# MoBA's queries and keys as one 512-column matmul for the high weights, with the result's halves added by ScalarE and VectorE

### What is the reference?

```python
for l in range(DEPTH):                      # 2
    h = rmsnorm(x, norm_mix)
    q_a, k_a, v_a, q_b, k_b, v_b, z, xbc, dt_raw = split_cols(h @ w_in, IN_SIZES)
    # q_a 512 columns, k_a and v_a 128 each (with RoPE); q_b, k_b, v_b 512 each; z 1024; xbc 1536; dt 16
    y_a, y_b, y_c = swa(q_a, k_a, v_a), moba(q_b, k_b, v_b), ssd(z, xbc, dt_raw)
    merged = sum_i sigmoid(h @ w_gate_i + b_i) * (y_i @ w_br_i)
    x = x + merged @ w_mix_out
    x = x + cross_attention(rmsnorm(x), rmsnorm(mem))
    x = x + square(relu(rmsnorm(x) @ w_up)) @ w_down
return rmsnorm(x, final_norm)
```

### What does the change do?

The four qkb units of a layer take the form of kx and qx. In place of three 256-column matmuls for each k tile (high weights with high activations, high weights with low activations, low weights with high activations), one 512-column matmul multiplies the high weights with both halves of the activations, and one 256-column matmul adds the low weights' product to the first half of the result. So a unit has 32 matmuls in place of 48, its result is 512 columns for each 128 rows, and a unit takes two PSUM banks in place of one. ScalarE copies the second half of each bank to `qkT_b` (two copies of 256 columns in place of one of 512), and VectorE then adds the first half and frees the bank. The banks go round by the order of opening, so other units get other banks too: in each layer's head

```diff
-BOTH_HALVES = ("kx", "qx")
+BOTH_HALVES = ("qkb", "kx", "qx")
...
-        half_out = Signal(sem("half_out"), 8)
+        half_out = Signal(sem("half_out"), 12)
...
                 act.wait_ge(*unit_done.at(l, u + 1))
-                if kind == "qkb":
-                    out_of_bank(l, (u, 0), qkT_b[:, 2 * j:2 * j + 2, :], two(bank((u, 0))))
-                elif kind in BOTH_HALVES:
-                    dst = k_xT if kind == "kx" else q_xT
+                if kind in BOTH_HALVES:
+                    dst = {"qkb": qkT_b, "kx": k_xT, "qx": q_xT}[kind]
                     for m in range(2):
                         ins = act.activation(dst[:, 2 * j + m, :], bank((u, m))[:, SEQ:2 * SEQ], ACT.Copy)
                     ins.then_inc(half_out.sem, 1)
...
-                    wait_read(pe, l, [(first_of("qkb", i), 0) for i in range(4)] + [unit_bank(U_VB, t) for t in range(TT)])
+                    wait_read(pe, l, [(first_of("qkb", i), m) for i in range(4) for m in range(2)] + [unit_bank(U_VB, t) for t in range(TT)])
...
                 if kind in BOTH_HALVES:
-                    dst = k_xT if kind == "kx" else q_xT
+                    dst = {"qkb": qkT_b, "kx": k_xT, "qx": q_xT}[kind]
                     dve.wait_ge(*half_out.at(l, half_count(u)))
                     for m in range(2):
                         dve.tensor_tensor(dst[:, 2 * j + m, :], dst[:, 2 * j + m, :], bank((u, m))[:, 0:SEQ],
                                           ALU.add).then_inc(free((u, m)), 1)
                     return
-                if not w["last"] or kind in ("qkb", "vb", "down"):
+                if not w["last"] or kind in ("vb", "down"):
                     return
```

### Where does the old version spend its time?

How to read it: one execution, slowest core, us unless ns; L and a number is a source line. 1 busy time by engine, 2 the same in 40 slices (tenths; PEclk the granted TensorE clock), 3 DMA queues, 4 the chain that set the end, 5 groups by cost and what they waited for, 6 DMA issues and landing times.

```text
span 1155.8 us, 16019 instructions
## 1 busy us (share of the span) xinstructions
PE 1144.4 (99%) x6307; PEld 973.7 (84%) x6307; DVE 789.1 (68%) x1209; ACT 602.2 (52%) x910; POOL 53.8 (5%) x93
## 2 busy tenths in 40 slices
PE   8999999999999999999999999999999999999997
PEld 7988888888888888888889888888888888888886
DVE  7977867977655485665578788669776546666565
ACT  5666655544544454444356666564545444544443
POOL 1000002200000000000000000132000000000000
PEclk9999999999999999999999999999999999999999
DMA  7844455575545365556457443665655443666660
GB/s 230 270 147 136 157 175 198 174 247 176 168 153 167 109 214 187 182 183 202 161 150 236 146 147 120 234 204 171 219 180 162 147 161 124 214 185 196 198 200 37
DMA packets 141703, 204.27 MB, mean 177 GB/s; under 512 B 7349, under 2 KB 79293, under 8 KB 141629
## 3 DMA queue, kind: packets, MB, share of 16 engines
q1 hardware_dynamic: 138596, 198.51, 52.6%
q10 hardware_dynamic: 3032, 4.75, 1.3%
HBM read 202.16 MB, written 1.08 MB: 176 GB/s over the span
## 4 chain that ended last, share of the span: by engine, by line
PE 97%; DVE 1%; ACT 1%; DMA 0%; issue 0%; POOL 0%; POOLq 0%; SPq 0%; ACTq 0%
PE psum L1220 17%; PE psum L1221 17%; PE psum L1223 17%; PE psum L1180 10%; PE psum L1181 5%; PE psum L1190 5%; PE psum L1202 3%; PE psum L1203 3%; PE psum L1204 3%; PE psum L1191 3%; PE psum L1245 1%; PE psum L1403 1%; PE psum L1472 1%; PE psum L1449 1%; PE psum L1390 1%; PE psum L1422 1%
## 5 line engine op out<-in xcount | busy, mean ns | idle before, releaser
L1580 DVE TENSOR_TENSOR w_lo<-raw,w_hi 128x2048 fp32r<-128x2048 f32 (+1 forms) x182 | 407.6, 2244 | 176.9 <-ACT w_hi L777 176.2
L777 ACT ACTIVATE w_hi<-raw 128x2048 fp32r<-128x2048 f32 (+1 forms) x182 | 342.1, 1881 | 192.5 <-PE psum L1223 172.8
L1180 PE MATMUL psum<-act_both,w_hi 128*128 128x512 f32 x512 | 181.8, 399 | 0.0
L1220 PE MATMUL psum<-w_hi,act_both 128*128 128x512 f32 (+1 forms) x384 | 151.9, 395 | 0.2
L1221 PE MATMUL psum<-w_lo,act_both 128*128 128x512 f32 (+1 forms) x384 | 146.4, 381 | 0.0
L1181 PE MATMUL psum<-act_both,w_lo 128*128 128x256 f32 x512 | 143.7, 281 | 0.0
L1223 PE MATMUL psum<-w_hi,act_both 128*128 128x512 f32 (+1 forms) x368 | 140.6, 382 | 0.0
L1180 PEld LDWEIGHTS psum<-act_both,w_hi 128*128 128x128 f32 x512 | 96.1, 188 | 24.3 <-DVE act_both L1609 0.7
L1220 PE MATMUL psum<-w_hi,relu_hi 128*128 128x512 f32 x256 | 100.1, 391 | 0.0
L1223 PE MATMUL psum<-w_hi,relu_lo 128*128 128x512 f32 x256 | 99.8, 390 | 0.0
L1221 PE MATMUL psum<-w_lo,relu_hi 128*128 128x512 f32 x256 | 99.7, 389 | 0.0
(11 more groups left out here) (270 smaller groups left out, 1916.9 us busy)
## 6 DMA issues: line engine op xcount, KB each, us to landing
raw<-in_w_in_dram SPq DMA_DIRECT2D x34, 1024.0 KB, 5.3
raw<-in_w_up_dram SPq DMA_DIRECT2D x32, 1024.0 KB, 5.5
raw<-in_w_down_dram SPq DMA_DIRECT2D x32, 1024.0 KB, 5.1
raw<-in_w_gate_dram SPq DMA_DIRECT2D x24, 1024.0 KB, 5.4
raw<-in_w_ckv_dram SPq DMA_DIRECT2D x16, 1024.0 KB, 5.3
raw<-in_w_br_ssd_dram SPq DMA_DIRECT2D x8, 1024.0 KB, 5.2
raw<-in_w_mix_out_dram SPq DMA_DIRECT2D x8, 1024.0 KB, 5.1
raw<-in_w_cq_dram SPq DMA_DIRECT2D x8, 1024.0 KB, 5.1
```

What stands on the lines that cost most here:

```text
L777: act.activation(w_hi[:, slot, 0:n], raw[:, slot, 0:n], ACT.Copy).then_inc(hi_ready.sem, 1)
L1180: pe.matmul(dst, m_hi[:, k, cs], act_both[:, :, k, :], start=k == 0, stop=False)
L1220: pe.matmul(dst, a_hi[:, k0 + k, ts], m_hi[:, k, :], start=first, stop=False)
L1580: dve.tensor_tensor(w_lo[:, slot, 0:n], raw[:, slot, 0:n], w_hi[:, slot, 0:n].bitcast(F32), ALU.subtract).then_inc(lo_ready.sem, 1)
```

### How long did it take before?

| | us |
|---|---|
| median of 3 runs | 1158.05 |
| the profiled execution's own time | 1157.54 |
| its span in the profile | 1155.8 |
| TensorE matmuls busy | 1144.4 (99%) |
| TensorE weight loads busy (they overlap the matmuls) | 973.7 (84%) |
| VectorE busy | 789.1 (68%) |
| ScalarE busy | 602.2 (52%) |

### What did the forecast say?

TensorE was taken to bound the kernel; from 1158.05 us, waits of +2.24 and +0.95 and -0.66 for shorter units gave +2.5, with about 0.1 for a restart 1160.6 us, 8 in 10 between 1159.2 and 1161.8.

### Did it help?

The kernel needs nearly the same time, 0.35% more.

The changed kernel takes 1161.77 us (median of 7 runs, 1161.13 to 1162.05); the kernel before took 1157.52 us beside it (7 runs, 1157.42 to 1158.21). The ratio is 1.0035, with a 95% interval of 1.0025 to 1.0044, so 4.2 us are lost. The profiled execution took 1161.97 us, its span is 1160.2 us.

What follows compares the result with a forecast made beforehand.

Steps and rivals of the forecast that it cites:

- TensorE bounds the stretch: Whole kernel: TensorE is 99% busy and the chain that ended last runs on it for 97%, so its stream decides.
- The new form saves 0.11 us for a unit, since the columns stay the same: qkb units: 5.64 us in place of 5.75, as kx shows; counted for qkb 1 to 3 of both layers, -0.66 us.
- kva waits for qa's tile 1, 2.24 us in layer 0 and 0.95 us in layer 1: kva's start: banks 0 and 1 both belonged to qa, so it waits for VectorE's RoPE of tile 1: +2.24 and +0.95 us.
- A restart of the matmul stream costs about 0.1 us: TensorE's matmul stream: an estimated 0.1 us for a restart, added to the sum of +2.5 us.
- VectorE's sums and ScalarE's copies fit into idle time: qkb units: VectorE's two added sums per unit and ScalarE's copies fit into these engines' idle time; no term in the sum.
- Later waits hand most of the delay back: Rival, behind kva: later waits return most of its delay and only the shorter units remain, 1158.05 - 0.88 = 1157.2 us.

### Why the prediction held for the waits and missed a term

The main cause: the change moves kva (SWA's keys and values) from PSUM banks 3 and 0 to banks 0 and 1, and so kva waits until VectorE has freed the second token tile of qa (SWA's queries). kva starts 2.2 us later in layer 0 and 0.9 us later in layer 1, and in layer 0 the half clock behind the wait costs some 1.3 us more; the shorter units give back about 0.7 us. With the banks moved alone, the old matmuls kept, the kernel took 1162.51 us against 1157.71; with the new form whole and kva in two other banks it took 1157.83 us.

The forecast was 1160.6 us from 1158.05, a loss of 2.6 us, and 4.2 us were lost. That 1161.77 us still lies inside the stated range, 0.03 us below its upper end of 1161.8, is luck: the kernel before ran at 1157.52 us beside it, 0.5 us lower than the figure that the sum started from, which hid a part of the missing term. Slower by over 0.2%, the outcome given 0.60, is what came.

- **TensorE bounds the stretch.** This held. TensorE is 99% busy in both kernels, and each idle time of it ahead of kva appears in the end time.
- **The new form saves 0.11 us for a unit, since the columns stay the same.** This held. The 16 pairs of matmuls of a qkb unit (MoBA's queries and keys, four units a layer) start (601.73 - 596.43) / 15 = 0.353 us apart, so a unit takes 5.65 us in place of 5.75. The busy time of single matmuls would have promised far more: three of 256 columns at 283 to 288 ns against one of 512 at 398 and one of 256 at 280. The matmuls overlap in the records, and only the distance of starts counts.
- **kva waits for qa's tile 1, 2.24 us in layer 0 and 0.95 us in layer 1.** This held. kva starts 31.18 - 29.00 = 2.18 us later in layer 0, in a profile whose VectorE rows all lie 0.06 us earlier. In layer 1 it starts at 603.13 in place of 599.16, 3.97 us later where the layer's head stood 3.03 us later: 0.94 us.
- **A restart of the matmul stream costs about 0.1 us.** This step missed, and it is the term that was sized wrong. It fits layer 1, where kva's first two matmuls start 0.20 us apart and the next 0.125, and the granted clock is 1.00. In layer 0 it does not. Behind the 2.38 us without a matmul TensorE's granted clock was 0.52 over 31.2 to 34.6 us, and 15 matmuls started 0.227 us apart for 0.125, 1.5 us more. With 16 extra matmuls put into that wait the clock stayed at 1.00, and from kva's start to the next turn the kernel took 12.04 us in place of 13.37. Some 0.15 us come back, because the next unit, xbc 0, which before started just as its weight split ended, no longer waits for it. The sum of +2.5 us with +1.3 for the clock is 3.8 us, and 4.2 were measured; what is left is within the spread between runs (1161.13 to 1162.05).
- **VectorE's sums and ScalarE's copies fit into idle time.** In the changed kernel this is so only because of the longer wait: VectorE's two sums stand ahead of kva's third weight split in layer 0. Where kva did not wait for the bank (the kernel with kva in two other banks), its third part waited 0.77 us for that split. In each layer a later softmax wait also grew by 0.08 us.
- **Later waits hand most of the delay back.** This rival did not come true: the profiles' shift of +3.0 us at the end of layer 0 and of +4.1 at the last matmul is still the sum of the two heads.

The new form itself is worth at most a little: with the first qkb unit of each layer left in the old form, so that kva kept its banks, and the other three in the new one, the kernel took 1157.14 us against 1157.71, with an interval of the ratio from 0.9985 to 1.0004.

### What carries over to other kernels?

Where buffers go round in the order of opening, a unit that takes one more shifts the buffers of all that follow: write the table of who gets whose buffer before and after, and read from the trace when each old owner frees it. A merge of matmuls that keeps the columns saves only what the distance of starts shows, here 0.11 us in 5.75. And an idle time of TensorE is priced with what its clock does behind it: in the profiles here 2.4 us of waiting cost 1.3 us more at half clock, while behind 0.9 us of waiting the clock stayed up.

### What was not expected of the hardware?

The granted clock behind an idle time: 0.52 and 0.50 behind 2.38 us and 2.31 us in layer 0 of two kernels (the changed one, and the one with the banks moved alone), 1.00 behind 0.90 us and 0.78 us in layer 1 of the same kernels, and 1.00 behind 0.77 us in layer 0 of the kernel with kva in other banks.

The clock also differs between executions of like code. In the profile of the changed kernel whose wait in layer 0 was filled with 16 matmuls the granted clock over 10 to 14 us was 0.57, and the first matmuls of layer 0 ran slowly; in the changed kernel, with the same code there, it was 1.00. The first rows show that stretch with the filled wait, the last ones with the changed kernel:

```profile
10.94 1.22 PE L1248 MATMUL psum<-w_lo,act_both 128*128 128x512 f32 x2 [0.23 <-DVE w_lo L1723]
11.96 2.26 PE L1248 MATMUL psum<-w_hi,act_both 128*128 128x512 f32 x6
```

```profile
10.93 0.73 PE L1243 MATMUL psum<-w_lo,act_both 128*128 128x512 f32 x2 [0.46 <-DVE w_lo L1718]
11.50 1.68 PE L1243 MATMUL psum<-w_hi,act_both 128*128 128x512 f32 x6
```

Among the 23 runs of the kernel before, the seven with a mean granted clock of 0.997 took 1157.76 to 1158.46 us and the other 16, at 0.998 to 1.0, took 1157.18 to 1157.89. So some of the spread between runs goes with the clock. What makes it differ was not tried.
